# The first gate and up tiles of a hybrid decoder step: three output tiles side by side, weights in halves, squares later

**Trace summary.** One profiled execution on the slowest core, in us unless ns is written; L12 is line 12 of the kernel. 1 busy time (PEld: TensorE's weight loads), 2 busy tenths in 40 slices (PEclk: granted clock), 3 DMA queues, 4 the chain that ended last, 5 costly groups with the idle time before them and its releaser, 6 DMA issues.

```text
span 1050.5 us, 15389 instructions; the slowest of 8 cores (1044.7 to 1050.5 us)
## 1 busy us (share of the span) xinstructions
PE 1025.9 (98%) x5636; PEld 849.2 (81%) x5636; DVE 751.0 (71%) x1253; ACT 605.1 (58%) x1026; POOL 249.0 (24%) x256
## 2 busy tenths in 40 slices
PE   6999999999999999899999999999999999999997
PEld 4888888888888878788888889999999567666674
DVE  6545444444344359688999888988777899888996
ACT  4523333222222245768787856766656888788885
POOL 2000000000111220465665555222232910200000
PEclk9999999999999999899999999999999999999999
DMA  8432333332323253445444567997685999999990
GB/s 255 125 101 89 95 98 100 100 95 86 100 90 97 93 170 103 104 117 124 117 135 126 157 189 238 340 324 257 218 239 169 309 340 329 333 321 331 340 328 16
DMA packets 53123, 191.67 MB, mean 182 GB/s; under 512 B 6192, under 2 KB 6480, under 8 KB 52904
## 3 DMA queue, kind: packets, MB, share of 16 engines
q1 hardware_dynamic: 50424, 180.80, 54.3%
q0 software_dynamic: 2336, 9.32, 3.8%
q10 hardware_dynamic: 288, 0.56, 0.2%
HBM read 188.02 MB, written 3.13 MB: 182 GB/s over the span
## 4 chain that ended last, share of the span: by engine, by line
PE 88%; DVE 5%; DMA 3%; ACT 3%; issue 1%; POOL 0%; SPq 0%; ACTq 0%; DVEq 0%
PE psum L506 43%; PE psum L757 17%; PE psum L524 14%; PE psum L525 6%; DVE wlo L1374 2%; DMA wraw<-w 1%; PE psum L878 1%; DMA x<-x_in 1%; DVE cacc L1454 1%; ACT whi L959 1%; PE psum L633 1%; PE psum L648 1%; PE psum L645 1%; DMA A<-cum_rows 1%; PE psum L866 1%
## 5 line engine op out<-in xcount | busy, mean ns | idle before, releaser
L959 ACT ACTIVATE whi<-wraw 128x1024 fp32r<-128x1024 f32 (+1 forms) x345 | 357.3, 1045 | 301.3 <-PE psum L506 229.5
L1374 DVE TENSOR_TENSOR wlo<-wraw,whi 128x1024 fp32r<-128x1024 f32 (+1 forms) x310 | 379.0, 1237 | 100.3 <-ACT whi L959 97.8
L506 PE MATMUL psum<-xhl,whi 128*128 128x512 f32 (+1 forms) x1088 | 334.8, 391 | 9.7 <-DVE xhl L1379 9.6
L506 PEld LDWEIGHTS psum<-xhl,whi 128*128 128x128 f32 x1088 | 201.4, 190 | 52.2 <-issue 13.0
L506 PE MATMUL psum<-xhl,wlo 128*128 128x512 f32 (+1 forms) x544 | 210.0, 386 | 0.0
L506 PEld LDWEIGHTS psum<-xhl,wlo 128*128 128x128 f32 x544 | 103.2, 190 | 21.2
L524 PE MATMUL psum<-xhl_late,whi 128*128 128x400 f32 x352 | 104.0, 365 | 0.0
L1834 POOL TENSOR_TENSOR wlo<-wraw,whi 128x512 fp32r<-128x512 f32 x68 | 85.6, 1289 | 48.2 <-DVE yall L1569 29.7
L525 PE MATMUL psum<-xhl_late,wlo 128*128 128x200 f32 x352 | 89.7, 255 | 0.0
L757 PE MATMUL psum<-whi,xchi 128*72 128x512 f32 (+1 forms) x200 | 76.2, 381 | 1.0 <-DVE wlo L1374 0.5
L757 PE MATMUL psum<-wlo,xchi 128*72 128x512 f32 (+1 forms) x200 | 75.2, 376 | 0.0
(11 more groups left out here) (273 smaller groups left out, 1751.0 us busy)
## 6 DMA issues: line engine op xcount, KB each, us to landing
wraw<-w SPq DMA_DIRECT2D x328, 512.0 KB, 10.6
wraw<-w SPq DMA_DIRECT2D x16, 384.0 KB, 3.4
A<-cum_rows POOLq DMA_DIRECT2D x16, 200.0 KB, 5.7
x<-x_in SPq DMA_DIRECT2D x4, 512.0 KB, 10.5
hends<-ssm_state_t POOLq DMA_DIRECT2D x1, 2048.0 KB, 14.5
ssm<-hends POOLq DMA_DIRECT2D x4, 512.0 KB, 6.6
kv_kept<-cache_kv POOLq DMA_DIRECT2D x1, 480.0 KB, 6.5
cst<-consts ACTq DMA_DIRECT2D x1, 442.5 KB, 3.6
```

What stands on the lines that cost most here:

```text
L506: done = pe.matmul(tile_of(m, c0, c1), wt[s][:, k * P:(k + 1) * P], rhs[r](UNIT * a + k, c0, c1), start=first and k == 0 and i == 0, stop= ...
L959: act.activation(hi, raw, ACT.Copy).then_inc(weights_hi, 1)
L1374: dve.tensor_tensor(lo, raw, hi.bitcast(F32), ALU.subtract).then_inc(weights_lo, 1)
```

**Timings so far.**

- median of 3 runs: 1052.82 us
- profiled execution: 1052.24 us
- its span on the slowest core (7): 1050.5 us
- TensorE matmul busy: 1025.9 us, 98%
- VectorE, ScalarE, GpSimd busy: 71%, 58%, 24%
- TensorE's longest wait: 9.6 us, at the start, for the first low part of x
- low part of one tile of x, VectorE, without GpSimd beside it: 0.75 us (1.50 us for two)
- TensorE's next wait: 3.9 us, in the mixer, for a convolved tile

**Computes.**

```python
def rmsnorm(x, g):
    xf = x.astype(jnp.float32)
    y = xf * lax.rsqrt(jnp.mean(xf * xf, axis=-1, keepdims=True) + NORM_EPS)
    return (y * g.astype(jnp.float32)).astype(x.dtype)

def swiglu(h, w_gu, w_down):
    g, u = jnp.split(h @ w_gu, 2, axis=-1)
    return (jax.nn.silu(g) * u) @ w_down

def trunk(x, ssm_in, conv_in, k_buf, v_buf, p):
    ...
    for layer in range(DEPTH):
        ...
        x = x + 0.5 * swiglu(rmsnorm(x, p['ffn1_norm'][layer]), p['ffn1_w_gu'][layer], p['ffn1_w_down'][layer])
        h = rmsnorm(x, p['mix_norm'][layer])
        ...
        x = x + out
        x = x + 0.5 * swiglu(rmsnorm(x, p['ffn2_norm'][layer]), p['ffn2_w_gu'][layer], p['ffn2_w_down'][layer])
    y = rmsnorm(x, p['final_norm'])
```

**Change tried.** SyncE loads the first half (k 0 to 3) of the three leading units in turn with x's tiles 0, 1 and 2-3, then the second halves, then x's tiles 4-5 and 6-7. ScalarE and VectorE split these units in halves. TensorE does three output tiles side by side in a fixed order of k, and the norm's matmul stands behind the fourth tile in place of the third. Ahead of all, TensorE does six matmuls of 256 columns on a buffer of zeros. GpSimd's squares of x start once the low parts of all of x are made. The parameters come in two transfers, the first norm's gains ahead. The diff is without its declarations of semaphores and of the buffer of zeros (`zeros` is the buffer silu[0]).

```diff
--- before.py
+++ after.py
@@ -188,6 +188,14 @@
 
 
 GROUP_NORMS = tuple(4 * g + 4 for g in range(GROUPS - 1))
+
+
+X_PARTS = ((0, 1), (1, 2), (2, 4), (4, 6), (6, 8))
+X_PART = [i for i, (a, b) in enumerate(X_PARTS) for _ in range(a, b)]
+TOGETHER = 3
+TOGETHER_ORDER = (((0,), (0, 1)), ((1,), (0, 1)), ((0, 1), (2,)), ((2,), (0, 1, 2)), ((3,), (0, 1, 2)), ((4, 5), (0, 1, 2)),
+                  ((6, 7), (0, 1, 2)))
+HALVES = (slice(0, UNIT * P // 2), slice(UNIT * P // 2, UNIT * P))
 
 
 NORM = {"gu0": 0, "dt": 1, "gu1": 2, "kv": 3}
@@ -474,12 +485,17 @@
                 cols = slice(0, WIDTH[n] * P)
                 sp.dma_start(wraw[SLOT[n]][:, cols], w[n, :, cols]).then_inc(raw_loaded[SLOT[n]], 16)
 
-            load(0)
-            for k in range(0, NK, 2):
-                sp.dma_start(x[:, k:k + 2, :], x_in[:, k:k + 2, :]).then_inc(x_loaded[k // 2], 16)
-                if k == 0:
-                    load(1)
-            load(2)
+            def load_x(i):
+                k0, k1 = X_PARTS[i]
+                sp.dma_start(x[:, k0:k1, :], x_in[:, k0:k1, :]).then_inc(x_loaded[i], 16)
+
+            for n in range(TOGETHER):
+                sp.dma_start(wraw[SLOT[n]][:, HALVES[0]], w[n, :, HALVES[0]]).then_inc(half_loaded[n], 16)
+                load_x(n)
+            for n in range(TOGETHER):
+                sp.dma_start(wraw[SLOT[n]][:, HALVES[1]], w[n, :, HALVES[1]]).then_inc(raw_loaded[SLOT[n]], 16)
+            load_x(3)
+            load_x(4)
             for n in range(3, PLAN["end"]):
                 load(n)
             for ready, h in ((y_last, 1), (y_ready, 0)):
@@ -494,7 +510,11 @@
             def split_unit(n, m, a, rhs, parts, first, last, ks=None, k_wait=None):
 
                 s, ks = n % NSPLIT, range(WIDTH[n]) if ks is None else ks
-                if ks[0] == 0:
+                if n < TOGETHER and ks[0] < NK // 2:
+                    pe.wait_ge(half_lo, n + 1)
+                elif n < TOGETHER:
+                    pe.wait_ge(*lo_done(n))
+                elif ks[0] == 0:
                     if a == 0:
                         pe.wait_ge(evicted, BEFORE[m])
                     pe.wait_ge(*lo_done(n))
@@ -546,17 +566,17 @@
             def gate_up(ph, wide, c0):
                 n, m, first = PLAN[ph], TILE[ph], 0
                 if not wide:
-                    first = 2
-                    for k in range(0, NK, 2):
-                        for i in range(first):
-                            split_unit(n + i, m + i, 0, x_parts, ALL, True, True, range(k, k + 2), (xg_lo, NK * XSPLIT[ph]))
+                    first = TOGETHER
+                    for ks, tiles in TOGETHER_ORDER:
+                        for i in tiles:
+                            split_unit(n + i, m + i, 0, x_parts, ALL, True, True, ks, (xg_lo, NK * XSPLIT[ph]))
                 for i in range(first, 2 * NF):
                     k_wait = (xg_lo, NK * XSPLIT[ph]) if i == 0 else None
                     if wide:
                         wide_unit(n + i, m + i, 0, xhl_late, LATE, True, True, k_wait=k_wait)
                     else:
                         split_unit(n + i, m + i, 0, x_parts, ALL, True, True, k_wait=k_wait)
-                    if i == (1 if wide else 2):
+                    if i == (1 if wide else 3):
                         norm(NORM[ph], c0)
 
             def down(ph, wide):
@@ -928,6 +948,9 @@
                 o_unit(7, between=last_turn)
                 keep_busy(bank[7], 3)
 
+            pe.wait_ge(zeros_set, 1)
+            for _ in range(6):
+                pe.matmul(bank[6][:, 0:2 * P], zeros[:, 0:P], zeros[:, 0:2 * P], start=True, stop=True)
             gate_up("gu0", False, 0)
             down("down0", False)
             mixer()
@@ -944,7 +967,12 @@
 
         @block.scalar
         def _(act):
-            act.dma_start(prm[:], params).then_inc(prm_loaded, 16)
+            act.dma_start(prm[:, 0:G_MIX], params[:, 0:G_MIX]).then_inc(gains_loaded, 16)
+
+            def split_half_hi(n, part):
+                act.wait_ge(raw_loaded[SLOT[n]] if part else half_loaded[n], 16)
+                cols = HALVES[part]
+                act.activation(whi[n][:, cols], wraw[SLOT[n]][:, cols], ACT.Copy).then_inc(weights_hi if part else half_hi, 1)
 
             def split_hi(n):
                 if n >= PLAN["end"]:
@@ -1326,19 +1354,24 @@
                 token_rms(e)
 
             act.preload_act_table_set("natural_log_exp_and_others")
-            split_hi(0)
-            act.wait_ge(prm_loaded, 16)
+            split_half_hi(0, 0)
+            act.wait_ge(gains_loaded, 16)
             act.wait_ge(eps_set, 1)
             for k in range(NK):
-                act.wait_ge(x_loaded[k // 2], 16)
+                act.wait_ge(x_loaded[X_PART[k]], 16)
                 gained(k, G_FFN1, 0)
-                if k in (1, 7):
-                    split_hi(1 if k == 1 else 2)
+                if k < 2:
+                    split_half_hi(k + 1, 0)
+                if k == 3:
+                    for n in range(TOGETHER):
+                        split_half_hi(n, 1)
+            act.dma_start(prm[:, G_MIX:NPARAM], params[:, G_MIX:NPARAM]).then_inc(prm_loaded, 16)
             act.dma_start(cst[:], consts).then_inc(cst_loaded, 16)
             act.activation(sqsum[:, 0:T], x[:, 0, :], ACT.Square).then_inc(sumsq, 1)
             for k in range(2, NK, 2):
                 act.activation(firstsq[:, k - 1, :], x[:, k, :], ACT.Square).then_inc(first_squared[0], 1)
             split_hi(3)
+            act.wait_ge(prm_loaded, 16)
             gate_up("gu0", 0, 0, hAhi)
             residual("down0", 3, G_MIX, 0)
             mixer()
@@ -1372,6 +1405,12 @@
                 if n == PLAN["dt"]:
                     (hi, lo), raw = dt_parts(n % NSPLIT), raw.rearrange("p (k c) -> p k c", k=NK)
                 dve.tensor_tensor(lo, raw, hi.bitcast(F32), ALU.subtract).then_inc(weights_lo, 1)
+
+            def split_half_lo(n, part):
+                dve.wait_ge(weights_hi if part else half_hi, n + 1)
+                cols = HALVES[part]
+                dve.tensor_tensor(wlo[n][:, cols], wraw[SLOT[n]][:, cols], whi[n][:, cols].bitcast(F32), ALU.subtract).then_inc(
+                    weights_lo if part else half_lo, 1)
 
             def gained_lo(k, at, q, c0):
                 dve.wait_ge(xg_hi, NK * q + k + 1)
@@ -1788,14 +1827,16 @@
                 turned_lo(e, G_FFN2 + NK, 0)
                 split_lo(n + 3)
 
-            split_lo(0)
-            dve.wait_ge(prm_loaded, 16)
+            dve.memset(zeros[:, 0:2 * P], 0.0).then_inc(zeros_set, 1)
+            split_half_lo(0, 0)
+            dve.wait_ge(gains_loaded, 16)
             for k in range(NK):
                 gained_lo(k, G_FFN1, 0, 0)
-                if k in (1, 7):
-                    split_lo(1 if k == 1 else 2)
-            conv_params = prm[:, G_CONVB:NPARAM]
-            dve.tensor_scalar(conv_params, conv_params, 0.5, None, ALU.mult).then_inc(conv_prm, 1)
+                if k < 2:
+                    split_half_lo(k + 1, 0)
+                if k == 3:
+                    for n in range(TOGETHER):
+                        split_half_lo(n, 1)
             for k in range(1, NK):
                 if k == 4:
                     split_lo(3)
@@ -1803,6 +1844,9 @@
                 dve.wait_ge(first_squared[k % 2], (k + 1) // 2)
                 dve.wait_ge(sumsq, k)
                 dve.tensor_tensor(sqsum[:, 0:T], sqsum[:, 0:T], firstsq[:, k - 1, :], ALU.add).then_inc(sumsq, 1)
+            dve.wait_ge(prm_loaded, 16)
+            conv_params = prm[:, G_CONVB:NPARAM]
+            dve.tensor_scalar(conv_params, conv_params, 0.5, None, ALU.mult).then_inc(conv_prm, 1)
             gate_up("gu0", 0, 0, hAlo, hAhi)
             residual("down0", 3, G_MIX, XSPLIT["dt"], 0, 0.5)
             mixer()
@@ -1940,8 +1984,9 @@
                 pool.dma_start(Chead[:], cache_head).then_inc(att_loaded, 16)
 
             pool.memset(eps[:], EPS).then_inc(eps_set, 1)
+            pool.wait_ge(xg_lo, NK)
             for k in range(1, NK, 2):
-                pool.wait_ge(x_loaded[k // 2], 16)
+                pool.wait_ge(x_loaded[X_PART[k]], 16)
                 pool.tensor_tensor(firstsq[:, k - 1, :], x[:, k, :], x[:, k, :], ALU.mult).then_inc(first_squared[1], 1)
             pool.dma_start(kv_kept_out, cache_kv).then_inc(cache_moved, 16)
             squares(1, TILE["down0"], 0)
```

More of the change, by code:

```diff
@@ L373, in build @@
         weights_lo, weights_lo_pool = sem("weights_lo"), sem("weights_lo_pool")
-        x_loaded = [sem(f"x_loaded{k}") for k in range(0, NK, 2)]
+        x_loaded = [sem(f"x_loaded{i}") for i in range(len(X_PARTS))]
+        half_loaded = [sem(f"half_loaded{n}") for n in range(TOGETHER)]
+        half_hi, half_lo, gains_loaded = sem("half_hi"), sem("half_lo"), sem("gains_loaded")
         prm_loaded, cst_loaded, eps_set = sem("prm_loaded"), sem("cst_loaded"), sem("eps_set")
@@ L412, in build @@
```

(1 more changed line is left out.)

**After the run.** Change in run time: +0.59%.

The changed kernel takes 1058.72 us (median of 4 runs, 1057.59 to 1059.18 us) against 1052.95 us for the kernel before, timed beside it: 5.8 us or 0.59% slower, ratio 1.0059 with a 95% interval of 1.0046 to 1.0072.

The account below looks back on a forecast made before the run. TensorE was taken to bound the kernel (98% busy). 1052.8 us plus 1.8 us for the fifth tile's later start plus 2.6 us for slower work after the pause gave 1057.2 us; forecast 1057.0 us, range 1054.4 to 1059.2 us.

Parts of the forecast that it names:

- The wait behind the norm: Before the fifth tile: 6.05 us from the norm's matmul to the end of its weights' split, TensorE idle about 5 us.
- The slow restart: After TensorE's pause before the fifth tile: the same work takes 2.6 us longer, as seen after the mixer's 3.88 us wait.
- Nothing gives it back: In the tiles that follow: VectorE and ScalarE have slack but TensorE has none, so the lost time stays lost.
- The gain in front: First four tiles: 36 matmuls done by about 16.8 us, four tiles by about 30.5 us, TensorE some 3.5 us ahead.

**Why the kernel became slower, and how far the prediction held.**

**The main cause.** The norm's matmul was moved from behind the third to behind the fourth output tile, while ScalarE went on splitting the fifth tile's weights only after the norm's root. TensorE then stands for 5.2 us on every core, with the clock at its 1.2 GHz level behind the pause. The kernel before with this one line moved took 1060.51 us, 7.8 us more; the changed kernel with the line put back took 1052.93 us, and with the weights split ahead of the root 1051.51 us, against 1052.7 us for the kernel before beside them. The new front (halved transfers, three tiles side by side) gives back about 2 us of the 7.8 us, which leaves the 5.8 us measured.

**The wait behind the norm: right.** It was forecast as 6.05 us from the norm's matmul to the fifth tile, taken from the same steps in the kernel before, where the fourth tile hid them. The chain after shows 40.55 - 34.47 = 6.08 us: the norm's matmul, root, table, high part, low part. On core 7 of the kernel before, the low part was ready at 34.57 us and the fifth tile began at 34.87 us. Splitting the weights first removed the wait with the norm left where it was, so it was a wait for the weights and not for the norm.

**The slow restart: right.** 2.6 us were forecast from the mixer, where the same work took 5.80 us after a wait of 3.9 us and 3.21 us without. Behind the new pause the matmuls took 1.7 to 3.1 us more than at full pace, 2.6 us on the mean of the cores. That the size fits so well is in part luck: it was read from one core, and on another core of the kernel before the same step of the mixer ran at full pace behind a wait of 2.37 us. With eleven matmuls filling the pause the kernel took 1056.12 us in place of 1058.72 us, 2.6 us less, and the granted clock at 41 to 45 us was 1.00 in place of 0.50 to 0.79 on the eight cores. The Trainium skill (TensorE: Matmul & The Clock Gate, section "What's actually happening") says that the half rate is the default and that activity lifts it; the trace agrees, with 0.50 behind the pause and 1.00 where the pause was filled. The same page of the Trainium skill puts back-to-back matmuls of 512 columns at 426.7 ns on the cold array (section "Wait — 56ns, not 53.3ns?"); here the twelve from 11.41 to about 16.6 us on core 1 lie 0.43 us apart. The kernel's own pace at the 2.4 GHz level is 0.227 us.

**Nothing gives it back: right.** The wait and the restart cost 7.8 us when only they were added (the kernel before with the norm's matmul moved), and 5.3 + 2.5 us by its trace, mean of the cores. TensorE's later waits, behind 60 us, were 7.3 us in all in that kernel as in the kernel before; in the changed kernel they were 6.9 us.

**The gain in front: mis-sized.** The prediction had TensorE 3.5 us ahead when four tiles are done (the norm's matmul at 30.5 us). Measured were 1.6 us by the norm's matmul, mean of the cores (33.2 us against 34.8 us for four tiles in the kernel before), and 1.8 us by whole kernels: 1060.51 us for the kernel before with the norm's matmul moved, 1058.72 us with the new front on top. The transfers reckoned with came as forecast: x's tiles 4 and 5 landed at 15.38 us on core 1 against 15.4 us. The step that failed was that half the work of three tiles, 36 matmuls, would be done by 16.8 us, with the zeros helping the pace. On core 1 it had done 18. The first half of the second unit landed at 7.94 us and the second tile of x at 9.76 us, TensorE stood 1.65 and 0.66 us for them, and from about 9.4 to 16.3 us it ran at half pace. The norm's matmul started at 34.3 us there, 3.8 us behind the forecast; twelve matmuls at 0.43 in place of 0.227 us, from 11.41 us on, are 2.5 us of this. So the fifth tile starts 3.8 us later than before on the mean (39.3 against 35.6 us) and not 1.8 us later. 3.8 + 2.6 = 6.4 us, and 5.8 us were measured, with an interval of 4.8 to 7.6 us. The forecast of 1057.0 us was 1.7 us too low, and this term alone is short by 2.0 us.

**The zeros.** The six matmuls on zeros ahead of the first tile were taken to help the pace. Without them the kernel took 1058.50 us, the same within the intervals, though the norm's matmul started 1.0 us later on the mean of the cores; their worth in time is open. In the changed kernel they end between 5.7 and 6.7 us, three matmuls of the first tile follow at full pace, and then the wait for the second unit comes. Behind the waits of this stretch five of eight cores fell to half pace; the three that kept the full pace (3, 5 and 6) reached the norm's matmul at 31.4 to 32.7 us, the others at 32.9 to 34.5 us. Half pace came without the zeros too. What sets off the lower clock in the front was not isolated.

**Not foreseen: the late squares.** They cost nothing in the changed kernel, as the sum is ready at 28.6 us and the norm runs at 34.3 us. With the norm put back behind the third tile, TensorE waited up to 3.0 us for them and then ran at half pace on four of the eight cores, and the time was that of the kernel before: 1052.93 us.

**What to carry to other kernels.**

Before moving one engine's instruction later, list what other engines do only after it, and ask which of TensorE's tiles now lies over that stretch: here a 6 us chain on ScalarE and VectorE was hidden by one tile of 5.5 us and the norm's own matmul of 0.9 us, with 0.3 us to spare. Such a chain is better cut by putting work that does not need the result, like the next weights' split, ahead of the wait for it. Price a pause of TensorE as its length plus the matmuls at the lower clock behind it, and judge a faster start on all cores, at the next point where something waits: here it was worth 1.6 us there, on the mean, and not the 3.5 us of the forecast. A wait filled with idle matmuls keeps the clock (2.6 us here) but not the wait's own length; taking the wait away was worth 7.2 us.

**What the runs showed that was not expected.**

- The lower clock also came behind waits much shorter than the pause, and not on every core. In the front TensorE was busy to 7.7 us, stood 1.65 us, and was granted 0.91 at 8 to 10 us and 0.50 from 10 to 16 us on core 1. Core 5 waited 1.8 us for the same weights and kept 1.00. In the mixer of the kernel before, the clock read 0.50 on core 2 behind a wait of 2.24 us and 1.00 on core 0 behind one of 2.37 us. Behind the new pause of 5.2 us it was the lower clock on all eight cores.
- Where TensorE had not worked before, the profile's granted clock does not show the half pace: in the kernel without the zeros it reads 1.00 at 8 to 10 us while a matmul of 512 columns takes 0.63 us (0.39 us later on). The durations show it, the column does not.
- In the new front the transfers slow down early. On core 1 the stretch from 4 to 8 us moved 142 GB/s against 288 GB/s before, and 8 to 12 us moved 399 GB/s against 277 GB/s. On the mean of the cores it was 161 against 252 GB/s and then 299 against 302 GB/s. Rows of 2 KB in place of 4 KB, more transfers in the queue, and the order of landing changed together; which of them it is was not tried.
